# Twelve shifted copies and four weight remainders moved to GpSimd, and a new order of the work around them

## The diff under test

In layer 0 the twelve shifted copies that SyncE issued are issued by GpSimd, behind the scatter of the rotated rows, and count on a semaphore of their own. The remainders of `u2`, `q0`, `q2` and `k` of layer 0 are formed by GpSimd (`lo_part_ahead`), which waits only for the unit's `w_hi` and for its `w_lo` buffer. VectorE builds the `WB` blocks before `wide_powers()`, and its remaining remainders, carrier tables and one modulation result stand in another order. TensorE turns the `WB` blocks back two at a time from `u3` on, and does one chunk of layer 1's modulation behind `v` and not behind `za0`. Layer 1 is not changed.

```diff
--- before.py
+++ after.py
@@ -90,7 +90,7 @@
 
 
 
-QUADS = ((("q1", 1, 0), ("za0", 1, 1), ("za3", 0, 4), ("zs0", 1, 2), ("zs3", 0, 5), ("out4", 1, 3)),
+QUADS = ((("q1", 1, 0), ("v", 1, 1), ("za3", 0, 4), ("zs0", 1, 2), ("zs3", 0, 5), ("out4", 1, 3)),
          (("za3", 1, 4), ("zs3", 1, 5)))
 QUAD_LOADS = ({"q1": 0, "za2": 1, "zs0": 2, "zs3": 3, "glu1": 4, "out5": 5}, {"za0": 0, "zs3": 1})
 
@@ -98,10 +98,14 @@
 EARLY = (["ss4", "ss5", "u0", "u1"] + [f"ss{m}" for m in range(6, 16)], ["u2", "u3", "u0", "u1"])
 EARLY_AT = "out3"
 CACHES_AT = "q1"
-SKEW_AT = ([None] * 2 + ["zs0"] * (T - 2),
+SKEW_AT = ([None] * 2 + ["pool"] * (T - 2),
            [None] * 2 + ["za2", "za2", "za3", "za3", "zs0", "zs0"])
+SKEWS_FIRST = 32 * SKEW_AT[0].count("pool")
 GATES_AT = (3, 5)
 HL = 2
+
+
+LO_BY_POOL = ("u2", "q0", "q2", "k")
 
 
 def chunk_units(x):
@@ -133,7 +137,7 @@
 
 AM_JOBS = [(0, f"am{x}") for x in range(4)] + [(own, f"am{x}") for own, x in CHUNKS]
 ADA_JOBS = AM_JOBS[:4] + [(0, "sinks")] + AM_JOBS[4:]
-TURNED_AFTER = ({"u3": (0, 1, 2, 3), "q0": (4, 5), "q1": (6,), "q2": (7,)},
+TURNED_AFTER = ({"u3": (0, 1), "q0": (2, 3), "q1": (4, 5), "q2": (6,), "q3": (7,)},
                 {"out7": (0, 1, 2, 3), "rms": (4, 5), "u1": (6, 7)})
 
 
@@ -152,7 +156,7 @@
         if l == 0:
             jobs += [(l, "rms"), (l, "rb")]
             jobs += [(0, f"at{x}") for x in range(4)] + [(0, f"CT{n}") for n in range(4)]
-            jobs += [(l, x) for x in ("WB0", "WB1", "WB2", "WB3", "WB4", "WB5", "WB6", "WB7", "h0")]
+            jobs += [(l, x) for x in ("WB0", "WB1", "WB2", "WB3", "WB4", "WB5", "WB6", "h0", "WB7")]
         else:
             jobs += [(l, x) for x in ("WB0", "WB1", "WB2", "WB3", "rms", "rb", "WB4", "WB5", "WB6", "WB7", "h0")]
         if ahead:
@@ -455,7 +459,7 @@
         blocks_set = sem("blocks_set")
         rest_in, bbar_ready, sinks_turned = sem("rest_in"), sem("bbar_ready"), sem("sinks_turned")
         vcache_in = sem("vcache_in")
-        cache_in, h0_in, skew_in = sem("cache_in"), sem("h0_in"), sem("skew_in")
+        cache_in, h0_in, skew_in, skew_first = (sem(n) for n in ("cache_in", "h0_in", "skew_in", "skew_first"))
         u_out, u_back, y_out, y_back = sem("u_out"), sem("u_back"), [sem(f"y_out{h}") for h in range(2)], sem("y_back")
         kv_stored, state_stored, cache_copied, y_stored = (sem(n) for n in
                                                             ("kv_stored", "state_stored", "cache_copied", "y_stored"))
@@ -611,7 +615,8 @@
                         sp.wait_ge(*work.taken(l, f"y{n}"))
                     for t in range(1, T, 2):
                         sp.dma_start(y_turned(h, t), y_half(h, t)).then_inc(y_out[h], 16)
-                sp.wait_ge(skew_in, (l + 1) * 2 * T * 16)
+                sp.wait_ge(skew_first, SKEWS_FIRST)
+                sp.wait_ge(skew_in, (l + 1) * 2 * T * 16 - SKEWS_FIRST)
                 for m in range(MT):
                     sp.wait_ge(y_out[m // 2], (l + 1) * 128)
                     sp.dma_start(ycp[:, m, :], y_dram[m * 8:(m + 1) * 8].rearrange("g c t j -> (g c) (t j)"))\
@@ -986,12 +991,12 @@
                 if l:
                     kernels()
                 project(l, "v")
+                modulations(l, "v")
                 values(l)
 
                 if l == 0:
                     kernels()
                 project(l, "za0")
-                modulations(l, "za0")
                 project(l, "za1")
                 if l + 1 < DEPTH:
                     turn_modulation(l + 1, 1)
@@ -1044,7 +1049,8 @@
                 pe.wait_ge(H_ready, (l + 1) * 2)
                 carried(0)
                 carried(1)
-                pe.wait_ge(skew_in, (l + 1) * 2 * T * 16)
+                pe.wait_ge(skew_first, SKEWS_FIRST)
+                pe.wait_ge(skew_in, (l + 1) * 2 * T * 16 - SKEWS_FIRST)
                 local(0)
                 carried(2)
                 local(1)
@@ -1721,6 +1727,8 @@
             def lo_part(l, n):
 
                 unit = DENSE[n]
+                if l == 0 and unit in LO_BY_POOL:
+                    return
                 dve.wait_ge(hi_done, l * len(DENSE) + n + 1)
                 if n >= HL or l:
 
@@ -1987,18 +1995,20 @@
                 prompt_lo(7)
                 if l == 0:
                     higher_powers()
+                    lo_part(0, 2)
                     inputs_scaled()
+                    lo_part(0, 3)
+                    for m in range(4):
+                        if m >= 2:
+                            lo_part(0, m + 2)
+                        turned_inputs(m)
                     wide_powers()
-                    for m in range(4):
-                        lo_part(0, m + 2)
-                        turned_inputs(m)
                     dve.wait_ge(sinks_turned, 1)
                     dve.wait_ge(sinks_in, 48)
                     cp(small[:, :, S_SINKS:S_SINKS + KV],
                        ada.bank(0, "sinks")[:, 0:DEPTH * KV].rearrange("p (l s) -> p l s", l=DEPTH))\
                         .then_inc(ada.emptied(0, "sinks"), 1)
                     outputs_summed()
-                    carriers(0, 0)
                     dve.wait_ge(rest_in, 16)
                 else:
                     for m in range(4):
@@ -2016,17 +2026,19 @@
                 if l:
                     carriers(l, 2)
                 lo_part(l, 6)
+                if l == 0:
+                    carriers(0, 0)
                 lo_part(l, 7)
                 carriers(l, 3 if l else 1)
                 lo_part(l, 8)
                 dve.wait_ge(*work.ready(l, "h0"))
                 cp(Hst[:, :, :, JP:J], work.bank(l, "h0")[:, 0:2 * P].rearrange(
                     "p (r b i) -> p r i b", r=2, b=NB)).then_inc(work.emptied(l, "h0"), 1)
+                if l + 1 < DEPTH:
+                    modulation_of(l + 1, 0)
                 if l == 0:
                     carriers(0, 2)
                 lo_part(l, 9)
-                if l + 1 < DEPTH:
-                    modulation_of(l + 1, 0)
                 if l == 0:
                     carriers(0, 3)
                     lo_part(l, 10)
@@ -2390,9 +2402,29 @@
                 for v in range(KV):
                     nc.gpsimd.dma_start(rope_rows(v, 0, 16), pair_rows(0, v, 0, 16)).then_inc(rope_back, 16)
 
+            def lo_part_ahead(unit):
+
+                n = DENSE.index(unit)
+                pool.wait_ge(hi_done, n + 1)
+                pool.wait_ge(*proj.ready(0, DENSE[n - HL]))
+                tt(w_lo[:, n % HL, :], place(0, unit), w_hi[:, n % HL, :].bitcast(F32), ALU.subtract)\
+                    .then_inc(used_of(0, unit), 1)
+                pool.wait_ge(used_of(0, unit), uses_at(0, unit))
+
+            for unit in LO_BY_POOL[:3]:
+                lo_part_ahead(unit)
             state_zeros(0)
+            pool.wait_ge(hblk_zero, 2)
+            for unit in LO_BY_POOL[3:]:
+                lo_part_ahead(unit)
             rope_gather(0)
             rope_scatter(0)
+            pool.wait_ge(zeros_set, 4)
+            pool.wait_ge(*work.taken(0, "K0"))
+            for s in range(SKEW_AT[0].count(None), T):
+                for h in range(2):
+                    nc.gpsimd.dma_start(Toep[s * GC:(s + 1) * GC, h::2, s * GC:P],
+                                        Ksb[h * GC:(h + 1) * GC, :, 0:P - s * GC]).then_inc(skew_first, 16)
             for l in range(1, DEPTH):
                 prepare(l)
                 state_zeros(l)
```

## What the kernel has to compute

```python
    h = rms_norm(x, norm_g) * (1.0 + scale) + shift
    proj = h @ w_in
    q, k, v, za, u, zs = jnp.split(proj, SPLIT_IDX, axis=-1)
    q = rope_partial(q.reshape(Bn, L, N_Q_HEADS, HEAD_DIM), pos)
    k = rope_partial(k.reshape(Bn, L, N_KV_HEADS, HEAD_DIM), pos)
    ...
    ya = attend(q, k, v, sinks)
    ys, hT_re, hT_im = s5_branch(u, h0_re, h0_im, a_re, a_im, log_dt, b_re, b_im,
                                 c_re, c_im, d, w_glu, b_glu)
    mix = jnp.concatenate([ya * jax.nn.silu(za), ys * jax.nn.silu(zs)], axis=-1)
    x = x + gate * (mix @ w_out)
```

## The kernel as it stood

| | before |
| --- | --- |
| median of 3 runs | 379.22 us (376.41 to 381.08) |
| the profiled execution | 377.82 us, its span 376.0 us |
| mean granted clock | 0.968 |
| TensorE busy | 342.0 us (91%) |
| VectorE busy | 294.5 us (78%) |
| ScalarE busy | 191.7 us (51%) |
| GpSimd busy | 74.2 us (20%) |
| VectorE, one remainder 128x1024 | 1.26 us, 50 of them |
| GpSimd, one operation 128x512 | 1.06 to 2.16 us |
| chain that ended last: PE L711 | 49% |
| chain that ended last: SyncE's queue at L585 (the copies) | 7% |

### Profiler output for the unedited kernel

The page is one execution under the profiler, slowest core; times in us unless marked ns, Lnnn a source line. Parts: engine busy times, 40 slices in busy tenths (PEclk is TensorE's granted clock), DMA queues, the critical chain, the costliest instruction groups (busy, mean ns, idle before and its releaser), DMA issues.

```text
span 376.0 us, 8445 instructions
## 1 busy us (share of the span) xinstructions
PE 342.0 (91%) x3246; PEld 299.8 (80%) x3246; DVE 294.5 (78%) x676; ACT 191.7 (51%) x405; POOL 74.2 (20%) x73
## 2 busy tenths in 40 slices
PE   1998797988999779999999979999999999899995
PEld 0472587968889678879898979999887889779994
DVE  2558899999799745898799989886698279987863
ACT  2355471625463226886543574435626188873432
POOL 4201000020310641000299930000310000003430
PEclk9999996999999969999999969999999999999998
DMA  7999959797949997992999064295999676322304
GB/s 246 307 321 380 246 152 398 179 136 153 300 128 238 147 355 148 313 253 59 231 340 213 3 212 110 91 182 179 242 175 298 202 187 206 99 80 78 92 2 139
DMA packets 125894, 73.53 MB, mean 196 GB/s; under 512 B 63769, under 2 KB 112181, under 8 KB 125758
## 3 DMA queue, kind: packets, MB, share of 16 engines
q1 hardware_dynamic: 111742, 66.25, 64.8%
q10 hardware_dynamic: 13344, 5.51, 7.4%
q0 software_dynamic: 768, 1.23, 1.4%
HBM read 64.76 MB, written 6.59 MB: 190 GB/s over the span
## 4 chain that ended last, share of the span: by engine, by line
PE 54%; DVE 17%; SPq 14%; DMA 6%; ACT 4%; issue 3%; ACTq 1%; DVEq 0%
PE bank L711 49%; SPq L585 7%; SPq L541 3%; DVE w_lo L1732 3%; DMA u_sb<-in_w_ada 3%; DMA raw<-in_w_in 2%; SPq L550 2%; ACT R L1484 1%; PE bank L1222 1%; PE bank L1113 1%; DVE R L1864 1%; DVE R L1862 1%; PE bank L825 1%; DVE scan L1861 1%; DVE R L1859 1%
## 5 line engine op out<-in xcount | busy, mean ns | idle before, releaser
L711 PE MATMUL bank<-h_hi,w_hi 128*128 128x320 f32 x448 | 138.3, 321 | 4.9 <-DVE h_lo L1935 2.4
L711 PE MATMUL bank<-h_lo,w_hi 128*128 128x320 f32 x448 | 134.8, 313 | 0.0
L711 PEld LDWEIGHTS bank<-h_hi,w_hi 128*128 128x128 f32 x448 | 86.1, 192 | 11.6 <-issue 7.3
L711 PE MATMUL bank<-h_hi,w_lo 128*128 128x320 f32 x448 | 82.4, 314 | 4.1 <-DVE w_lo L1732 4.1
L711 PEld LDWEIGHTS bank<-h_lo,w_hi 128*128 128x128 f32 x448 | 86.1, 192 | 0.0
L711 PEld LDWEIGHTS bank<-h_hi,w_lo 128*128 128x128 f32 x448 | 71.0, 192 | 4.6 <-DVE w_lo L1732 4.6
L1732 DVE TENSOR_TENSOR w_lo<-raw,w_hi 128x1024 fp32r<-128x1024 f32 x50 | 63.1, 1264 | 14.5 <-ACT w_hi L1299 14.0
L1299 ACT ACTIVATE w_hi<-raw 128x1024 fp32r<-128x1024 f32 x50 | 52.7, 1054 | 27.5 <-PE bank L711 12.5
L2132 DVE CUSTOM_DVE_ANT_0 R<-bank,const,small 128x128 f32<-128x128 f32 (+2 forms) x40 | 14.0, 411 | 14.3 <-PE bank L711 14.3
L711 PE MATMUL bank<-R,Gm 128*128 128x96 f32 x128 | 18.2, 305 | 3.7 <-ACT R L1468 2.7
L1484 ACT ACTIVATE R<-R,sm 128x128 f32<-128x128 f32 (+2 forms) x40 | 17.6, 442 | 6.0 <-issue 4.4
(11 more groups left out here) (332 smaller groups left out, 611.4 us busy)
## 6 DMA issues: line engine op xcount, KB each, us to landing
R<-in_w_ada SPq DMA_DIRECT2D x34, 512.0 KB, 6.6
raw<-in_w_in SPq DMA_DIRECT2D x32, 256.0 KB, 5.2
raw<-in_w_in SPq DMA_DIRECT2D x14, 512.0 KB, 6.0
raw<-in_w_out SPq DMA_DIRECT2D x32, 128.0 KB, 3.1
raw<-in_w_out SPq DMA_DIRECT2D x16, 256.0 KB, 3.8
raw<-in_w_ada SPq DMA_DIRECT2D x4, 512.0 KB, 8.0
R<-in_w_in SPq DMA_DIRECT2D x4, 512.0 KB, 11.2
raw<-in_w_glu SPq DMA_DIRECT2D x4, 512.0 KB, 5.6
```

Of the source, the lines that this page charges most:

```text
L711: return nc.tensor.matmul(out_, lhsT, rhs, start=start, stop=stop, skip_group_check=free)
```

## On the chip

New time over old: 1.0236, so slower.

The changed kernel took 388.41 us (median, 386.33 to 388.93) against 379.22 us before: ratio 1.0236, 95% interval 1.0175 to 1.0297. It is slower by 9 us, where 371.0 us, 8 us faster, had been forecast.

What follows compares the result with a forecast made beforehand. TensorE was taken to bound the kernel, standing still in two stretches of layer 0. Gains of 5 to 6 and 2 to 6 us, 7 to 12 together, less some for contention and hidden loads, gave 371.0 us (365.5 to 377.5).

Steps and rivals of the forecast that it cites:

- The step on the copies: Around layer 0's states' outputs: with the twelve copies on GpSimd the weight load goes out in time; 2 to 6 us gained.
- The late load: Weight load behind SyncE's twelve copies in layer 0: TensorE waits 2.7 us, then clock 0.71 costs about 3 us; avoidable.
- The step on the projections: Layer 0's u and q projections: GpSimd forms four remainders while VectorE goes on; 5 to 6 us saved.
- The named waits: Layer 0's u and q projections: TensorE waits 4.1 us for VectorE's remainders, which the change was to relieve.
- its sum of 7 to 12 us: Whole kernel: 5 to 6 us at the projections plus 2 to 6 us around the states' outputs, before some taken off.
- The other side: Layer 0's copies: if GpSimd issues them at over 2.5 us each, TensorE waits some 10 us; time about 382 us.
- slower by over 2%: Whole kernel: the changed kernel takes over 2% longer than before; chance 0.06.

## Review

### Why the prediction was wrong

**The main cause.** The kernel became 9 us slower because the twelve shifted copies of layer 0 were given to GpSimd's queue. With only the copies given back to SyncE the kernel took 379.3 us, 1.003 times the kernel before (378.2 us on that chip); with only the copies moved in the kernel before it took 389.6 us, 1.026 times. Both directions agree.

**The step on the copies (2 to 6 us gained) failed; it cost the 9 us.** The prediction took a copy's price from the time of one issue, allowed 1 to 2 us each, and expected them to end about when TensorE wants them. An issue takes 0.56 us, less than that. But GpSimd issues three, then idles until they have landed: 8.9, 7.0 and 2.6 us between the groups, 25.5 us for twelve, where SyncE had taken 16.1 us. They also started at 117.3 us behind the rotary scatter, against 111.8 us. TensorE, which used them at 130.5 us before, got them at 144.0 us. The wait itself shows as 5.6 us, because TensorE was late too; whenever it was earlier it only waited longer: 8.3 us with the remainders on VectorE, 9.9 us with the sinks' copy moved forward, 13.2 us in the kernel before with only the copies moved.

**Why the copies are slow from GpSimd.** Its groups do not overlap. In the changed kernel the third copy landed 9.1 us after its issue, and the next was issued 0.4 us later. SyncE went on issuing while its copies were under way, although a copy took as long to land: the first ones, of 96 KB, 6.7 us from SyncE and 6.9 us from GpSimd. The room for descriptors sets the size of a group but is not what makes it slow: half as much again made groups of five, the fifth copy then took 11.1 us to land, and the twelve took 24.1 us. Part of the slowness is what the change itself let loose. In SyncE's queue the copies stood ahead of 512 KB weight loads and held them back; taken out, the loads went out at 113 us beside the copies. When the loads were held until the copies had landed, copies of 64 KB landed in 2.9 and not 6.5 us, the second gap fell from 7.0 to 2.6 us, and the twelve took 19.8 us; TensorE then waited 6.7 us for the loads, and the kernel took 387.1 us. Of the 12.6 us that GpSimd needed beyond SyncE's 12.9 us (copies given back, all else as changed), 5.7 us thus went with the loads and 6.9 us stayed with the pauses. With one trace of each these shares are rough. The Trainium skill (DMA: Bandwidth & Descriptors, section Issuing engines are not separate DMA queues) says that DMAs of all issuing engines run on the same 16 DMA engines, so that another issuer saves only the time of issuing. The runs agree: the issuer changed, and copy and load took each other's time.

**The late load.** The prediction expected the 2.7 us wait behind the late weight load and the low clock after it to go. The wait did go, but one of 5.6 us for the copies, with a clock of 0.66 over ten microseconds, took its place. What it was worth was sized rightly: 2.7 us of wait and about 3 us of clock. With the copies on SyncE and all else as changed both went, and TensorE ran from the first to the last local matmul in 6.8 us, not 12.5. There it was because TensorE came 5.6 us later while the load was issued 2.3 us earlier, so the gain only paid for the delay.

**The step on the projections (5 to 6 us gained) failed too; it lost time.** The named waits did fall, from 4.1 to 0.6 us, but TensorE started the block states `S` at 95.2 us, not 88.4. The prediction let VectorE go on while GpSimd subtracts, four remainders of 1.2 us lighter; from its sum of 7 to 12 us it took only about 1 us off (from the middle), for contention of the two engines and hidden loads together. The trace shows otherwise: beside each of three remainders on GpSimd (2.4 to 2.5 us, within the 2.1 to 4.2 us estimated; twice the longer row would be 4.3) one VectorE operation is stretched, from 0.69 to 2.87 us for one of 128x512, 6.4 us in all. So a remainder that saves VectorE 1.2 us cost it 2.1 us or more in three cases of four; only the last met an idle VectorE. VectorE's busy total stayed at 294.5 us, and its chain to the carried states, which was to come forward by 5 to 6 us, came later: TensorE started the carried part at 133.0 and not 125.3 us. With the four remainders back on VectorE no such operation was left, `S` started at 91.0 us, and the time, 385.3 us, was no longer than with them on GpSimd. The Trainium skill (GPSIMD Engine Reference, section Key points) says that GpSimd shares its SBUF interfaces with VectorE and contends with instructions that have two SBUF inputs; the stretched operations all have two, and the trace agrees.

**A wait that the prediction did not look for.** A copy of 128x4 numbers (0.16 us) on VectorE frees a PSUM bank that TensorE's modulation chunk behind q1 needs. The wide powers and four blocks stand ahead of it in both kernels, but VectorE came to it at 80.7 us and not 76.0. The three stretched operations account for that: they added 6.4 us, two remainders fewer ahead of the copy took off about 2.3 us, and VectorE began its powers 0.6 us later, 4.7 us together. TensorE, which came there 2.2 us earlier, waited 6.6 us, with a clock of 0.53 in that stretch. Moving the copy forward removed this wait, but q3's remainder, also late on VectorE, then took 5.5 us: VectorE had no room there, and one wait hid another. With SyncE's copies and all the rest of the change TensorE starts the `S` blocks at 93.6 us, 5.2 us later than before, and only the vanished load stall brings the total back to even. No run has the copies on SyncE and the remainders on VectorE together, so what the new order is worth by itself stays open.

**The other side, as it was named.** The prediction saw the danger in copies above 2.5 us each, with a wait of some 10 us, and put 382 us on it. They averaged 2.1 us each and the time was 388.4 us: the mechanism was named, but its threshold and its price were too mild, because the sum counted on 5 to 6 us gained ahead of it. The 6% given to slower by over 2% was too little.

### What to carry to other kernels

Before a DMA moves to another queue, ask what its place in the old queue held back: that work will now run beside it. Price a run of DMAs by their start, their landing and their number in flight, not by the time of one issue: GpSimd's groups here cost one full landing each. And do not count elementwise work as free on GpSimd while VectorE runs operations with two SBUF inputs: look in the trace for operations of VectorE that take several times as long as their like. When an order is changed, list who waits for each small instruction behind the long ones, a freed bank above all.

### What the runs showed of the hardware

GpSimd's DMA issues of 0.56 us stop after three with 1024 bytes of descriptor room per partition and after five with 1536, for copies of 16 partitions by 16 rows. The next group went out about 0.4 us after the last copy of the one before had landed. A copy of 64 KB landed in 6.5 us (median of two) beside weight loads and in 2.9 us with the loads held; those of 16 KB, when the loads were through, in 1.9 us. A VectorE operation with two SBUF inputs that met a 128x1024 subtraction on GpSimd (2.40 to 2.52 us) took 2.1 to 2.2 us longer, nearly the whole length of that subtraction.
